# Small gate and norm products spread over the key products of an mLSTM block, and the gate rows turned by transposes

## The edit

The small products of each group no longer follow one another: one or two of them go behind a tile's three key products. `sum_squares`, `spread_r` and the new `turn_rows` (and `own_columns`, now one product behind each of five tiles of the last head, not behind the first product of `wog`) are cut in that way, and the steps of the gate chain stand at earlier tiles: `spread_mu` behind tile 4 of head 2, before behind tile 3 of head 3. The fold of the high and low gate rows was a float32 product with a 0/1 matrix; now the 16 rows are turned by transposes into another bank, the first half of them already between the gate rows, and VectorE adds the two parts (one copy, one addition). VectorE's convolutions of the first half are cut by taps and put around the gate chain; its takes of the second half's keys and the query convolutions go behind the chain. ScalarE makes two first taps ahead of its table load, and splits `xn` 0 and 1 behind the query taps.

```diff
--- before.py
+++ after.py
@@ -183,7 +183,6 @@
...
         nmix = sb("nmix", [P, KT])
-        fold = sb("fold", [P, 2 * H])
         zz = sb("zz", [P, TT, 2 * H])
@@ -266,7 +265,7 @@
...
         gate_ps = PS[:, GATE_BANK, :]
-        z_ps = gate_ps[:, 0:TT * 2 * H].rearrange("p (c g) -> p c g", c=TT)
+        z_ps = PS[:, Q_BANK[0], 2 * QW:2 * QW + TT * 4 * H].rearrange("p (c g) -> p c g", c=TT)
         b_ps = gate_ps[:, P:P + R]
@@ -398,8 +397,6 @@
...
                              pattern=[[1, P]], channel_multiplier=-1).then_inc(const_ready, 1)
-            pool.wait_ge(const_ready, 11)
-            gp.tensor_tensor(fold[0:4 * H, :], ident[0:4 * H, 0:2 * H], ident[0:4 * H, 2 * H:4 * H], ALU.add).then_inc(const_ready, 1)
             for i, (dst, src) in enumerate(ROOTS):
@@ -476,23 +473,24 @@
...
             act.wait_ge(cols_loaded, 48)
+            first_tap(0, 0)
+            first_tap(0, 1)
             sc.preload_act_table_set("natural_log_exp_and_others")
-            for d in range(H):
-                first_tap(0, d)
-            hi_to(AT["xn", 0] + 1)
+            first_tap(0, 2)
             act.wait_ge(g_nabs, 1)
...
             sc.activation(lsig[:, :, :], lsig[:, :, :], ACT.Ln, bias=1.0).then_inc(g_log, 1)
+            first_tap(0, 3)
             rbc_copy(1)
-            hi_to(AT["xn", 1] + 1)
-
             act.wait_ge(q_taken, 1)
...
             sc.activation(IV[:, :, 0], invr, ACT.Copy).then_inc(iv_hi, 1)
+            hi_to(AT["xn", 0] + 1)
+            hi_to(AT["xn", 1] + 1)
@@ -720,19 +718,20 @@
...
-            def k_convolve(half, d):
+            def k_convolve(half, d, taps=range(1, TAPS)):
...
                 dve.wait_ge(k_tap, u + 1)
-                for j in range(1, TAPS):
+                for j in taps:
                     ins = v.scalar_tensor_tensor(out=dst, in0=src[:, j:j + BANK], scalar=conv[:, j, H + d:H + d + 1], in1=dst,
...
                         link(ins)
-                ins.then_inc(k_conv, 1)
+                    else:
+                        ins.then_inc(k_conv, 1)
@@ -762,16 +761,17 @@
...
             k_convolve(0, 0)
-            k_convolve(0, 1)
             dve.wait_ge(z_turned, 1)
+            link(v.tensor_copy(zz[:, :, :], z_ps[:, :, 2 * H:]))
+            link(v.tensor_tensor(zz[:, :, :], z_ps[:, :, 0:2 * H], zz[:, :, :], ALU.add))
             dve.wait_ge(root_ready, R_ROOT + 1)
-            link(v.tensor_tensor(zz[:, :, :], z_ps, rcol.unsqueeze(2).to_broadcast([P, TT, 2 * H]), ALU.mult))
+            link(v.tensor_tensor(zz[:, :, :], zz[:, :, :], rcol.unsqueeze(2).to_broadcast([P, TT, 2 * H]), ALU.mult))
             link(v.tensor_tensor(zz[:, :, :], zz[:, :, :], gate_b[:, :].unsqueeze(1).to_broadcast([P, TT, 2 * H]), ALU.add))
...
             link(v.tensor_scalar(lmin[:, :, :], fg, 0.0, None, ALU.min))
-            k_convolve(0, 2)
+            k_convolve(0, 1, (1,))
             v.tensor_scalar(rq, rcol, QSCALE, None, ALU.mult)
@@ -784,14 +784,8 @@
...
             ins.then_inc(g_lf, 1)
-            k_convolve(0, 3)
-            dve.wait_ge(g_b, 1)
-            link(v.tensor_tensor(acol[:, :, :], ig, b_ps.rearrange("p (c h) -> p c h", h=H), ALU.subtract))
-            v.tensor_scalar(acol[:, 0, :], acol[:, 0, :], invalid, None, ALU.add).then_inc(g_a, 1)
-            v.tensor_copy(bcol[:, :, :], b_ps.rearrange("p (c h) -> p c h", h=H)).then_inc(g_a, 1)
-            k_take(1, 0)
-            k_take(1, 1)
-
+
+            dve.wait_ge(rbc_ready, 2)
             product_wait(dve, "wq", 1)
@@ -801,6 +795,11 @@
...
             ins.then_inc(q_taken, 1)
+            dve.wait_ge(g_b, 1)
+            link(v.tensor_tensor(acol[:, :, :], ig, b_ps.rearrange("p (c h) -> p c h", h=H), ALU.subtract))
+            v.tensor_scalar(acol[:, 0, :], acol[:, 0, :], invalid, None, ALU.add).then_inc(g_a, 1)
+            v.tensor_copy(bcol[:, :, :], b_ps.rearrange("p (c h) -> p c h", h=H)).then_inc(g_a, 1)
+            k_convolve(0, 1, (2, 3))
@@ -824,7 +823,7 @@
...
             v.tensor_tensor_scan(amax[:, :], at_ps, ones[0:R, :], 0.0, ALU.max, ALU.mult).then_inc(g_rows, 1)
-            q_convolve(1)
+            k_convolve(0, 2, (1,))
             dve.wait_ge(g_top, 1)
@@ -834,7 +833,7 @@
...
             ins.then_inc(g_before, 1)
-            q_convolve(2)
+            k_convolve(0, 2, (2, 3))
             dve.wait_ge(g_mu, 1)
@@ -842,15 +841,20 @@
...
             spread_rows(1, m16[:, :]).then_inc(g_m, 1)
+            k_convolve(0, 3)
+            q_convolve(1)
+            q_convolve(2)
             q_convolve(3)
+            k_take(1, 0)
+            k_take(1, 1)
+            lo_to(AT["xn", 0] + 1)
             k_take(1, 2)
-            lo_to(AT["xn", 0] + 1)
-            k_take(1, 3)
-            lo_to(AT["xn", 1] + 1)
             dve.wait_ge(iv_hi, 1)
...
             k_convolve(1, 0)
+            k_take(1, 3)
             k_convolve(1, 1)
+            lo_to(AT["xn", 1] + 1)
             dve.wait_ge(g_em, 1)
@@ -1066,22 +1070,36 @@
...
-            def sum_squares(half):
-                pe.wait_ge(sq_summed, 2 * half + 2)
-                if half:
-                    pe.wait_ge(rbc_ready, half)
-                for c in range(4):
+            def sum_squares(half, tiles):
+
+                if tiles[0] == 0:
+                    pe.wait_ge(sq_summed, 2 * half + 2)
+                    if half:
+                        pe.wait_ge(rbc_ready, half)
+                for c in tiles:
                     ins = mm(PS[:, SPREAD_BANK, c:c + 1], sqsum[:, half, c * P:(c + 1) * P], one_col, start=True, stop=True)
-                ins.then_inc(ss_done, 1)
-
-            def spread_r(half):
-                pe.wait_ge(root_ready, R_ROOT + half)
-                for c in range(4):
+                    if c == 3:
+                        ins.then_inc(ss_done, 1)
+
+            def spread_r(half, tiles):
+
+                if tiles[0] == 0:
+                    pe.wait_ge(root_ready, R_ROOT + half)
+                for c in tiles:
                     ins = turn(PS[:, SPREAD_BANK, c * P:(c + 1) * P], rcol[:, 4 * half + c:4 * half + c + 1].to_broadcast([P, P]), ident[:, :])
-                ins.then_inc(r_spread, 1)
-
-
-            pe.wait_ge(const_ready, 12)
+                    if c == 3:
+                        ins.then_inc(r_spread, 1)
+
+            def turn_rows(tiles):
+
+                pe.wait_ge(z_copied, tiles[0] // 4 + 1)
+                for c in tiles:
+                    ins = turn(z_ps[:, c, :], zrow[0:4 * H, c * P:(c + 1) * P], ident[0:4 * H, 0:4 * H])
+                    if c == TT - 1:
+                        ins.then_inc(z_turned, 1)
+
+
+            pe.wait_ge(const_ready, 11)
             pe.wait_ge(gw_ready, 1)
@@ -1098,7 +1116,7 @@
...
-            sum_squares(0)
+            sum_squares(0, range(4))
             pe.wait_ge(xo_gained, 1)
@@ -1109,21 +1127,18 @@
...
                     if d == 1:
-                        spread_r(0)
+                        spread_r(0, range(4))
                 ins.then_inc(chunk_used, 1)
...
                     ins = gate_rows(2 + g, k)
-            ins.then_inc(z_done, 1)
-
-            def fold_rows():
-
-                pe.wait_ge(z_copied, 2)
-                for c in range(TT):
-                    ins = mm(z_ps[:, c, :], zrow[0:4 * H, c * P:(c + 1) * P], fold[0:4 * H, :], start=True, stop=True)
-                ins.then_inc(z_turned, 1)
+                    if g == 1 and k == 3:
+                        ins.then_inc(z_done, 1)
+                    elif g == 1:
+                        turn_rows([k])
+            turn_rows([3])
@@ -1155,38 +1170,43 @@
...
-            def own_columns():
-
-                pe.wait_ge(g_m, 2)
-                mm(r_ps, amax[0:1, :], one_col[0:1, :], start=True, stop=True)
-                for h in range(H):
+            def own_column(i):
+
+                if i == 0:
+                    pe.wait_ge(g_m, 2)
+                    ins = mm(r_ps, amax[0:1, :], one_col[0:1, :], start=True, stop=True)
+                else:
+                    h = i - 1
                     ins = mm(m_ps[:, h:h + 1], diag[:, 1, h * P:(h + 1) * P], one_col[0:R, :], start=True, stop=True)
-                ins.then_inc(g_em, 1)
+                if i == H:
+                    ins.then_inc(g_em, 1)
...
                 pe.wait_ge(k_evac, d + 1)
-                for i, (g, ks) in enumerate(((2, (0, 1)), (2, (2, 3)), (3, (0, 1)), (3, (2, 3)))):
-                    ins = key_tiles(g, d, ks)
-                    if d == 3 and i == 1:
+                for k in range(KT):
+                    ins = key_tiles(2 + k // 4, d, [k % 4])
+                    if d == 3 and k == 3:
                         ins.then_inc(chunk_used, 1)
-                    if i == 3:
+                    if k == 7:
                         ins.then_inc(k_done, 1)
-                    if d == 0 and i == 1:
-                        sum_squares(1)
-                    if d == 0 and i == 3:
-                        fold_rows()
```

(23 more changed lines are left out.)

## The program it belongs to

```python
proj = xn @ w_in
qk, v, o, g = jnp.split(proj, ...)
qk = jax.nn.silu(causal_dwconv(qk, conv_w))      # 4 taps
g = g + gate_b
i_pre, log_f = g[..., :H], jax.nn.log_sigmoid(g[..., H:])
...
b = jnp.cumsum(fc, axis=-1)                      # per chunk and head
m_t = jnp.maximum(b + m, jnp.max(b[t] - b[s] + i[s]))
s = (q @ k.T) * jnp.exp(dmat - m_t)
h = (s @ v + w_inter * (q @ C)) / jnp.maximum(jnp.abs(den), jnp.exp(-m_t))
...
h = x + mlstm(rmsnorm(x))
h = h + cross_attn(rmsnorm(h), rmsnorm(mem))
h = h + (silu(hn @ w_gate) * (hn @ w_up)) @ w_down
return rmsnorm(h) * norm_final
```

## Where the time went without the edit

| | us |
|---|---|
| median of three executions | 365.11 |
| the other two executions | 363.71 and 395.4 |
| the profiled execution, time | 364.39 |
| the profiled execution, span of the slowest core | 362.7 |
| spans of the eight cores | 355.6 to 362.7 |
| TensorE busy on the slowest core | 331.9 |
| VectorE busy | 245.9 |
| ScalarE busy | 203.4 |

### Its profile

One profiled execution on the slowest core, in us unless ns is written; L12 is line 12 of the kernel. 1 busy time (PEld: TensorE's weight loads), 2 busy tenths in 40 slices (PEclk: granted clock), 3 DMA queues, 4 the chain that ended last, 5 costly groups with the idle time before them and its releaser, 6 DMA issues.

```text
span 362.7 us, 4264 instructions; the slowest of 8 cores (355.6 to 362.7 us)
## 1 busy us (share of the span) xinstructions
PE 331.9 (92%) x1731; PEld 275.0 (76%) x1731; DVE 245.9 (68%) x272; ACT 203.4 (56%) x249; POOL 9.4 (3%) x24
## 2 busy tenths in 40 slices
PE   0799999999979998999999999999799999999582
PEld 0688988865559988999889888887588877777561
DVE  0766477784945697676597656377798777878823
ACT  1864445229743665456459547362975657676701
POOL 3000101000000000000000000000000000000000
PEclk9999999899989999899999999999999999999878
DMA  5999560017873196695698963469999999999401
GB/s 86 364 326 334 184 235 0 0 22 264 253 221 112 36 328 230 223 298 192 239 304 279 323 219 116 154 239 285 329 293 327 328 326 344 344 350 333 174 2 58
DMA packets 13684, 82.27 MB, mean 227 GB/s; under 512 B 2144, under 2 KB 2144, under 8 KB 4576
## 3 DMA queue, kind: packets, MB, share of 16 engines
q1 hardware_dynamic: 13664, 81.99, 68.7%
HBM read 81.46 MB, written 0.52 MB: 226 GB/s over the span
## 4 chain that ended last, share of the span: by engine, by line
PE 60%; issue 29%; DVE 5%; ACT 3%; DMA 2%; SPq 0%; DVEq 0%; POOLq 0%; POOL 0%; ACTq 0%
PE PS L1040 16%; PE PS L1042 16%; PE PS L1041 16%; PE PS L1048 5%; DVE kconv L731 2%; DMA raw<-xt 2%; PE PS L1060 1%; PE PS L1218 1%; PE PS L1332 1%; PE PS L1061 1%; PE PS L1281 1%; PE PS L1244 1%; PE PS L1125 1%; PE PS L1074 0%; ACT sf L492 0%
## 5 line engine op out<-in xcount | busy, mean ns | idle before, releaser
L678 DVE TENSOR_TENSOR rlo<-raw,rhi 128x2048 fp32r<-128x2048 f32 x61 | 138.8, 2288 | 31.3 <-ACT rhi L417 30.9
L417 ACT ACTIVATE rhi<-raw 128x2048 fp32r<-128x2048 f32 x61 | 115.7, 1913 | 34.5 <-DMA raw<-up 8.7
L1040 PE MATMUL PS<-rhi,THL 128*128 128x512 f32 (+1 forms) x144 | 56.4, 391 | 3.5 <-DVE rlo L678 2.1
L1041 PE MATMUL PS<-rlo,THL 128*128 128x512 f32 (+1 forms) x144 | 55.0, 382 | 0.0
L1042 PE MATMUL PS<-rhi,THL 128*128 128x512 f32 (+1 forms) x144 | 55.0, 382 | 0.0
L1040 PEld LDWEIGHTS PS<-rhi,THL 128*128 128x128 f32 x144 | 27.0, 188 | 11.3 <-DVE rlo L678 2.8
L1042 PEld LDWEIGHTS PS<-rhi,THL 128*128 128x128 f32 x144 | 27.0, 188 | 5.8
L1041 PEld LDWEIGHTS PS<-rlo,THL 128*128 128x128 f32 x144 | 27.1, 188 | 5.1
L1040 PE MATMUL PS<-rhi,WKH 128*128 128x512 f32 x64 | 27.0, 421 | 0.0
L1042 PE MATMUL PS<-rhi,WKL 128*128 128x512 f32 x64 | 26.3, 411 | 0.0
L1041 PE MATMUL PS<-rlo,WKH 128*128 128x512 f32 x64 | 26.2, 410 | 0.0
(11 more groups left out here) (201 smaller groups left out, 575.2 us busy)
## 6 DMA issues: line engine op xcount, KB each, us to landing
raw<-gate SPq DMA_DIRECT2D x11, 1024.0 KB, 8.5
raw<-up SPq DMA_DIRECT2D x11, 1024.0 KB, 9.3
raw<-down SPq DMA_DIRECT2D x11, 1024.0 KB, 10.4
raw<-xn SPq DMA_DIRECT2D x4, 1024.0 KB, 6.8
raw<-wog SPq DMA_DIRECT2D x4, 1024.0 KB, 5.6
raw<-wv SPq DMA_DIRECT2D x4, 1024.0 KB, 8.8
raw<-mk SPq DMA_DIRECT2D x4, 1024.0 KB, 6.6
raw<-wout SPq DMA_DIRECT2D x4, 1024.0 KB, 7.6
```

Source lines behind the costliest of these rows:

```text
L417: sc.activation(rhi[SLOT[m]][:, :], raw[SLOT[m]][:, :], ACT.Copy).then_inc(hi_ready, 1)
L678: v.tensor_tensor(rlo[SLOT[m]][:, :], raw[SLOT[m]][:, :], rhi[SLOT[m]][:, :].bitcast(F32), ALU.subtract).then_inc(lo_ready, 1)
L1040: mm(dst, wh, xh, start=first and k == 0, stop=False)
L1041: mm(dst, wh, xl, start=False, stop=False)
```

## A guess before measuring

It took TensorE to bound the kernel, through lowered clock and a wait for scores: 4.1 us, 1.8 us and the 0.34 us wait, about 6.2 us off the path, giving 359 us, range 354.5 to 364.5.

## Timing with the edit

Run time went up by 4.7%.

The changed kernel took 381.01 us, the median of four executions (380.39 to 381.87), beside 364.64 us for the kernel before (363.71 to 395.4). The ratio is 1.0468, with a 95% interval of 1.0413 to 1.0523: slower by 4.7%. It leaves out the execution of 395.4 us, of which the clocks of the cores are not on record. The loss differs from core to core: in each of the four executions after, two pairs of cores, not always the same ones, ran at a lower granted clock than the other four, and the time is that of the slowest core.

The account below looks back on a forecast made before the run.

Parts of the forecast that it names:

- the later stages taken to run at an unchanged clock: Stages after the scores: they run behind TensorE and ring buffers it frees, so most of 6.2 us should reach the end.
- savings in the key stage and around the scores: Key stage, 49 to 79 us: 1.8 us of clock loss; around the scores: 4.1 us of wait and clock loss.
- 3.6 us to be got back by making TensorE denser: Clock losses of 1.8 us in the key stage behind the fold and 1.8 us around the scaled-scores wait, both to go.
- Its way to a slower kernel: Gate chain steps with 0.6 to 1 us slack could each stall TensorE a microsecond, ending near 368 us; slower: chance 0.04.
- 6.2 us off the path: Whole kernel: sum of the wait and its clock loss, the key stage's clock loss and the short 0.34 us wait.
- Two clock losses of 1.8 us each: One at 49 to 79 us behind the fold (0.94 granted), one around the scaled-scores wait (0.91 granted); both should go.
- the 0.5 us that the transposes save: Key stage: transposes replacing the fold save some 0.5 us; returning to key products more often costs about as much.
- The wait for the scaled scores: TensorE idles 2.35 us because VectorE's second-half convolutions are late; with its clock loss, 4.1 us should go.
- The wait of ScalarE for the spread maximum: ScalarE stood 6.5 us; with the maximum at about 72 us instead of 80, its exponentials end about 8 us earlier.
- that of VectorE for the first tap: VectorE waited 4.7 us for ScalarE before the second half's convolutions; it should reach the scores about 6 us earlier.
- The short wait of 0.34 us: A TensorE wait of 0.34 us, forecast to go too.

## Review

### Why the prediction was wrong

**The main cause.** The prediction expected 359 us and the kernel took 381 us, 4.7% longer than before (ratio 1.0468, 1.0413 to 1.0523). The change took a block of five tiny products (`own_columns`, 1.2 us) from behind the first `wog` product and put them one at a time between key products. Without the block some pairs of cores lose clock in 16 of 18 executions of three kernels, and the slowest core sets the time of the whole; in the two of these executions that were traced, those pairs are held at 0.81 of the clock for about 160 us. On one chip, with this one part alone put into the kernel before, it took 379.2 us (364.18 us without it); the changed kernel took 380.45 us there, and 362.55 us with only its five products put back into one block, ahead of `wog`. In the profiled execution the lowered cores have spans of 376.1 to 379.8 us and the others 354.6 to 360.3 us, at the same instructions.

**The step that failed: the later stages taken to run at an unchanged clock.** The prediction added up savings in the key stage and around the scores, and let most of them reach the end because later stages run behind TensorE. It knew of a lower clock only as something that follows light work or a wait, counted 3.6 us to be got back by making TensorE denser, and had no term for what taking the block of `own_columns` apart could do to the clock behind it. There the whole loss arose: core 1 had 0.81 granted from about 91 to 250 us. The half that it counted held: the stretch of 49 to 79 us had 0.94 granted on cores 3 and 4 before, and has 1.00 on all eight after. Its way to a slower kernel, stalls of a tight gate chain, did not come: TensorE was busy 30.00 of 30 us in that stretch. That dense work as such brings the reduction is not shown: with the five products in one block ahead of `wog` the key stage keeps all its other interleaving, and no pair was lowered in 10 executions.

The Trainium skill, "TensorE: Matmul & The Clock Gate", section "Seeing it yourself", tells of a peak-current limiter that takes a die to 13/16 of the clock once three of its cores run dense matmuls, and holds it while the load lasts. The level agrees with the trace (13/16 is 0.8125; the stretches show 0.80 to 0.81). The extent and the end do not: cores 0 and 1 were lowered while 2 and 3 of the same die had a mean of 0.994, and core 1 was back at 0.99 in 250 to 260 us with TensorE busy for all of it. Here the measurement decides. That the reduction protects against current was not tried by any run; what is shown is which order of the products brings it.

**The step that was only mis-sized: 6.2 us off the path.** The single execution of the changed kernel without a lowered pair took 360.44 us, 3.7 us under the median of 364.18 us of the kernel before on that chip, whose executions lie between 360.95 and 368.16 us; with the five products in a block ahead of `wog` the gain was 0.3%, not clear of noise (ratio 0.9966, 0.9928 to 1.0004). So times near the forecast 359 us, where no pair is lowered, do not bear out its sum. Three of its terms were too large.

- Two clock losses of 1.8 us each, put down to the float32 fold of the gate rows and to TensorE's wait for the scaled scores, were read on the slowest core. All eight cores had that fold and that wait. But the loss in the key stage was there on cores 3 and 4 only, and that around the wait (100 to 120 us) on cores 3, 4, 5 and 7; the others had 1.00. Core 7 spanned 362.6 us without the first loss and core 6 spanned 360.9 us without either, where the slowest core had 362.7 us, so without the two the slowest of eight could become 1.8 us shorter at most, not 3.6 us.
- Putting one small product behind a tile is not free; the prediction took what this costs to be about the 0.5 us that the transposes save. In the timeline of core 2 after, which kept its clock, key tiles with one of the five products start 1.20 us apart:

```profile
77.80 0.50 PE L1044 MATMUL PS<-rhi,WKH 128*128 128x512 f32 x1
78.14 0.40 PE L1045 MATMUL PS<-rlo,WKH 128*128 128x512 f32 x1
78.38 0.39 PE L1046 MATMUL PS<-rhi,WKL 128*128 128x512 f32 x1
78.70 0.38 PE L1180 MATMUL PS<-ones,diag 32*128 32x1 f32 x2
79.00 0.50 PE L1044 MATMUL PS<-rhi,WKH 128*128 128x512 f32 x1
```

  A bare tile takes 0.70 us, so the five products cost 2.4 us, where the block had cost 1.2 us. From the first gate row to the first `wog` product it took 34.9 us after, with these products in it (core 2, 48.70 to 83.61 us), and 32.6 us before, without them (core 0, 47.25 to 79.81 us, also at full clock): the rest of the stage became no shorter.

- The wait for the scaled scores was put down to VectorE's convolutions, which were to end about 6 us earlier, and TensorE was to reach the wait 3 to 5 us earlier. Counted from the first gate row on cores at full clock (core 0 before, core 2 after), the convolutions end at 48.7 us in place of 50.5, and TensorE is through with its scores at 51.5 us in place of 50.6, so later. The wait fell from 2.35 to 1.16 us, 0.8 us of it by TensorE's own lateness; the products over the window start only 0.4 us earlier, at 52.6 us in place of 53.0. The last scores and the first of these products, before and after:

```profile
96.86 1.03 PE L1218 MATMUL PS<-QF,KF 128*128 128x96 f32 x8
100.24 0.50 PE L1040 MATMUL PS<-SH,rhi 128*128 128x512 f32 x1 [2.35 <-DVE SL L877]
```

```profile
99.13 1.03 PE L1238 MATMUL PS<-QF,KF 128*128 128x96 f32 x8
101.31 0.50 PE L1044 MATMUL PS<-SH,rhi 128*128 128x512 f32 x1 [1.16 <-DVE SL L881]
```

  The chain of waits of core 2 after shows who took over: the last `wog` product, then ScalarE's gate and split, then VectorE's split (start, us, what):

```profile
95.84 3.46 PE PS L1052 x8
99.30 0.02 issue
99.33 0.02 ACT ogate L513
...
99.91 0.63 ACT SH L529
100.54 0.02 issue
100.56 0.70 DVE SL L881
101.27 0.04 issue
101.31 0.50 PE PS L1044
```

  ScalarE makes the gate of the last `wog` product ahead of the split that TensorE needs, so TensorE now waits for its own product, and convolutions that end earlier still would not shorten this wait.

**What held.** The gate chain did become earlier: the spread maximum was done at 73.1 us (core 1 after; 80.2 us on core 4 before), where 72 us was forecast. The wait of ScalarE for the spread maximum fell from 6.5 to 4.6 us and that of VectorE for the first tap from 4.7 to 2.6 us (core 4 before, core 2 after). The short wait of 0.34 us inside the key stage is gone.

**What stays open.** Why a block of tiny products beside `wog` keeps the clock up; no run put a plain wait or other light work of the same length in its place. Whether the block guards better ahead of `wog` than behind its first product: on one chip no execution had a lowered pair either way (0 of 10 and 0 of 13), on the other it was 0 of 10 ahead and 12 of 45 behind, in three kernels. Why 1.9 us of light work in head 0 of the key stage only moved the fall from about 91 to about 147 us in the execution that was profiled. Which pairs fall changes from one execution to the next, and that was not explained either.

### What to carry to other kernels

In a program on all eight cores, taking a light stretch of TensorE apart can cost more than it saves: here 1.2 us of tiny products, in one block or one at a time, decided between 362 and 380 us. After such a change read span and granted clock of every core before any instruction; cores of one program that differ by 20 us at 0.91 and 0.99 say that the loss is in the clock and not in instructions that became dearer. And a wait has to be followed one more step: ask what would end it next once its present cause comes earlier.

### What the runs showed of the hardware that was not expected

- A granted clock of 0.81 that is neither full nor half, on pairs of neighbouring cores (0 and 1, 2 and 3, and so on), for about 160 us: 91 to 250 us on core 1 of the changed kernel, about 147 to 306 us with light work added in head 0.
- It costs by stage. From 91 to 250 us it made spans longer by some 20 us; on the pair that fell at 260 us, so mainly in the feed-forward (with light work added behind the first `wog` product), the spans were 361.0 and 366.0 us beside 357.5 to 362.2 us of the others, though the clock stayed at 0.81 to 350 us.
- Adding work made the kernel faster: 1.2 us more of products that nobody reads, 365.73 us, beside about 380 us of the changed kernel on two other occasions and of the changed kernel with light work in head 0 on the same chip.
- How often the kernel before loses clock differs between two chips: 12 of 25 executions had a pair with a mean of 0.95 or less on one, none of 13 on the other.
